# Output projection of a hybrid encoder: residual loaded by column group, the MLP's operand sums made by row tile

**Profile.** How to read it: one execution, slowest core, us unless ns; L and a number is a source line. 1 busy time by engine, 2 the same in 40 slices (tenths; PEclk the granted TensorE clock), 3 DMA queues, 4 the chain that set the end, 5 groups by cost and what they waited for, 6 DMA issues and landing times.

```text
span 2140.2 us, 32925 instructions; the slowest of 8 cores (2135.4 to 2140.2 us)
## 1 busy us (share of the span) xinstructions
PE 1958.7 (92%) x11144; PEld 983.2 (46%) x11144; DVE 1065.9 (50%) x1800; ACT 700.1 (33%) x1221; POOL 96.3 (5%) x183
## 2 busy tenths in 40 slices
PE   4999898989998879999995969999999999999994
PEld 3895444444555444444442424444444444444441
DVE  3444656553333444444421355555555555555557
ACT  4553445442444442222210243222222222222223
POOL 2000000000000000000000000000000000000000
PEclk9999999999999989999998979999999999999997
DMA  8541131423211444444358213444444444444433
GB/s 198 139 118 30 31 60 30 72 38 74 44 40 28 85 71 83 78 85 89 60 96 218 39 22 55 84 79 79 83 86 79 80 79 79 80 80 84 85 78 157
DMA packets 28955, 169.91 MB, mean 79 GB/s; under 512 B 3840, under 2 KB 3840, under 8 KB 15104
## 3 DMA queue, kind: packets, MB, share of 16 engines
q0 software_dynamic: 24480, 146.81, 38.0%
q1 hardware_dynamic: 4320, 21.01, 2.7%
HBM read 289.44 MB, written 8.39 MB: 139 GB/s over the span
## 4 chain that ended last, share of the span: by engine, by line
PE 81%; DVE 6%; DMA 5%; issue 4%; ACT 2%; another core or an unknown queue 1%; DVEq 0%; SPq 0%; ACTq 0%; POOL 0%; POOLq 0%
PE psum L752 27%; PE psum L826 20%; PE psum L518 7%; PE psum L503 7%; PE psum L783 5%; PE psum L485 5%; PE psum L513 4%; PE psum L813 3%; DMA arena<-xw 2%; DMA arena<-w_up 1%; DVE arena L1289 1%; DMA arena<-seen 1%; PE psum L655 1%; PE psum L472 1%
## 5 line engine op out<-in xcount | busy, mean ns | idle before, releaser
L752 PE MATMUL psum<-arena 128*128 128x512 bf16 x2688 | 631.3, 382 | 15.0 <-DVE arena L1423 12.6
L826 PE MATMUL psum<-arena 128*128 128x512 bf16 x2048 | 478.0, 380 | 3.9 <-DMA arena<-w_down 3.9
L1544 DVE TENSOR_TENSOR arena<-arena,psum 128x512 f32<-128x512 f32 x512 | 343.6, 686 | 210.2 <-PE psum L826 205.3
L752 PEld LDWEIGHTS psum<-arena 128*128 128x128 bf16 x2688 | 263.9, 98 | 336.5 <-issue 24.3
L826 PEld LDWEIGHTS psum<-arena 128*128 128x128 bf16 x2048 | 200.8, 98 | 247.0 <-issue 6.6
L503 PE MATMUL psum<-arena 128*128 128x512 bf16 x1024 | 239.9, 390 | 0.0
L518 PE MATMUL psum<-arena 128*128 128x512 bf16 x640 | 147.7, 386 | 14.5 <-ACT arena L1033 9.0
L503 PEld LDWEIGHTS psum<-arena 128*128 128x128 bf16 x1024 | 100.2, 100 | 118.0 <-issue 12.5
L813 PE MATMUL psum<-arena 128*128 128x512 bf16 x512 | 117.3, 391 | 25.6 <-DVE arena L1505 23.8
L783 PE MATMUL psum<-arena 128*128 128x512 bf16 x512 | 120.9, 379 | 1.3 <-ACT arena L1044 1.3
L485 PE MATMUL psum<-arena 128*128 128x256 bf16 x1024 | 116.7, 276 | 1.2 <-ACT arena L878 1.2
(11 more groups left out here) (173 smaller groups left out, 1674.4 us busy)
## 6 DMA issues: line engine op xcount, KB each, us to landing
arena<-w_up POOLq DMA_DIRECT2D x32, 1024.0 KB, 12.2
arena<-w_down POOLq DMA_DIRECT2D x64, 512.0 KB, 6.7
arena<-xw POOLq DMA_DIRECT2D x16, 1024.0 KB, 7.9
arena<-w_gate POOLq DMA_DIRECT2D x16, 1024.0 KB, 10.1
arena<-w_rec POOLq DMA_DIRECT2D x8, 1536.0 KB, 12.9
arena<-w_qk POOLq DMA_DIRECT2D x8, 1024.0 KB, 10.2
arena<-w_br POOLq DMA_DIRECT2D x16, 512.0 KB, 7.5
arena<-w_out POOLq DMA_DIRECT2D x4, 2048.0 KB, 27.5
```

What stands on the lines that cost most here:

```text
L752: ins = pe.matmul(bank, lhsT=lhs[:, k, :], rhs=rhs[:, k, :], start=first and k == 0, stop=k == 7, skip_group_check=not first)
L826: ins = pe.matmul(B[5 + n % 3], lhsT=hid[fb % 2][:, k, tt * 128:(tt + 1) * 128], rhs=wdn[cg][:, k, :], start=k == 0, stop=k == 3)
L1544: dve.tensor_tensor(out=hv, in0=hv, in1=B[5 + DOWN_AT[fb, tt, cg] % 3], op=ALU.add).then_inc(md.inc("d", fb, tt, cg), 1)
```

**Starting point.**

- time, median of 3 runs: 2142.36 us (2141.63 to 2145.73)
- the profiled execution's own time: 2141.98 us
- its span, slowest core: 2140.2 us
- TensorE busy: 1958.7 us (92%)
- VectorE busy: 1065.9 us (50%)
- ScalarE busy: 700.1 us (33%)
- granted TensorE clock, mean of the cores: 0.969 to 0.974
- residual loads (`xw` on SyncE's queue): 8 of 1024 KB, median 60.3 us to landing
- `w_out` loads 1 to 3: 2048 KB each, median 31.6 us to landing

**Task.**

```python
merged = gate_a * (y_a @ w_branch_a) + gate_b * (y_b @ w_branch_b)
h = x + merged @ w_out                      # 2048 x 2048, the output projection
u = rms_norm(h, norm_mlp_w)                 # over the 2048 columns of a row
h = h + square(relu(u @ w_up)) @ w_down     # 2048 -> 8192 -> 2048
return rms_norm(h, norm_final_w)
```

**Change tried.** The order of products becomes: column groups 0 and 1 for all rows; group 2 for rows 0 to 3; group 3 for rows 0 to 3 with turns between; then groups 2 and 3 for each row tile from 4 to 7. The residual is loaded in parts of 512 rows by 512 columns (1024 KB as before), those of groups 2 and 3 after the last product of group 0. `xn2`, the normed row tile, has three buffers instead of two. The sums t1 to t4 lie where MG was, and are made 128 rows at a time after each turn of rows 4 to 7; the weight sums of the first MLP pair are made before the last product is added. On TensorE, p1 of the second MLP pair goes ahead of the last turn.

```diff
-OUT = [("o", 0, t) for t in range(8)] + [("o", c, t) for c in (1, 2, 3) for t in range(4)]
-OUT += [("o", 1, 4), ("o", 1, 5), ("T", 0), ("o", 1, 6), ("T", 1), ("o", 1, 7), ("o", 2, 4), ("T", 2), ("o", 2, 5), ("T", 3)]
-OUT += [("o", 2, 6), ("o", 2, 7)] + [("o", 3, t) for t in range(4, 8)]
+OUT = [("o", c, t) for c in (0, 1) for t in range(8)] + [("o", 2, t) for t in range(4)]
+OUT += [("o", 3, 0), ("o", 3, 1), ("o", 3, 2), ("T", 0), ("o", 3, 3), ("T", 1), ("o", 2, 4), ("T", 2), ("o", 3, 4), ("T", 3)]
+OUT += [("o", 2, 5), ("o", 3, 5), ("T", 4), ("o", 2, 6), ("o", 3, 6), ("T", 5), ("o", 2, 7), ("o", 3, 7), ("T", 6)]
+RES = [(0, 0), (0, 1), (1, 0), (1, 1), (2, 0), (3, 0), (2, 1), (3, 1)]
+PE_MLP = MLP[:2] + [("up", "p1", 1)] + [x for x in MLP[2:] if x != ("up", "p1", 1)]
...
-        xn2 = [at(x * KB, [2048], BF16) for x in (1, 203)]
-        TM_ = [at(103 * KB + 8192 * i, [8, 512], BF16) for i in range(4)]
+        xn2 = [at(x * KB, [2048], BF16) for x in (1, 199, 203)]
+        TM_ = [MG[:, 8 * (i % 2):8 * (i % 2) + 8, 512 * (i // 2):512 * (i // 2) + 512] for i in range(4)]
...
-                for tt in range(8):
-                    if tt == 4:
+                for i, (cg, th) in enumerate(RES):
+                    if i == 1:
                         sp.wait_ge(*gp.at("a1", 15))
-                    sp.dma_start(out=hres[:, tt, :], in_=xw[1024 + tt * 128:1024 + (tt + 1) * 128, :]).then_inc(hl[tt].inc(), 16)
+                    elif i == 4:
+                        sp.wait_ge(*op_.at("o", 0, 7))
+                    src = xw[1024 + 512 * th:1536 + 512 * th, cg * 512:(cg + 1) * 512].rearrange("(t p) c -> p t c", p=128)
+                    sp.dma_start(out=hres[:, 4 * th:4 * th + 4, cg * 512:(cg + 1) * 512], in_=src).then_inc(hl[i].inc(), 16)
...
-                turn_rows(4)
-                for n, item in enumerate(MLP):
-                    if n == 1:
-                        turn_rows(5)
-                    elif n == 2:
-                        turn_rows(6)
+                for n, item in enumerate(PE_MLP):
+                    if n == 3:
                         turn_rows(7)
...
# ScalarE
                 norm_mid(0)
                 norm_mid(1)
-                for tt in range(8):
-                    rows_in(tt)
+                norm_mid(2)
+                rows_in(0)
+                norm_mid(3)
+                rows_in(1)
+                for tt in range(2, 8):
                     if tt + 2 < 8:
+                        rows_in(tt)
                         norm_mid(tt + 2)
+                rows_in(6)
+                rows_in(7)
...
# VectorE
+                def row_sums(i):
+                    own = slice(128 * i, 128 * i + 128)
+                    last = i == 3
+                    dve.wait_ge(*oa.at("ev", 4 + i, 7))
+                    dve.wait_ge(*od.at("ev", 4 + i, 15))
+                    dve.wait_ge(*op_.at("o", 3, 4 + i))
+                    dve.tensor_tensor(out=TM_[0][:, :, own], in0=b12[:, :, own], in1=b11[:, :, own],
+                                      op=ALU.subtract).then_inc(md.inc("t1") if last else md.inc("t1", i), 1)
...
                 for item in OUT:
                     if item[0] == "T":
                         rows_in(item[1])
+                        if item[1] == 6:
+                            norm_mid(7)
+                        if item[1] >= 4:
+                            row_sums(item[1] - 4)
                         continue
...
-                    if cg == 0:
-                        dve.wait_ge(*hl[tt].at())
-                    else:
-                        dve.wait_ge(*od.at("o", cg - 1, tt))
+                    dve.wait_ge(*hl[RES.index((cg, tt // 4))].at())
                     dve.tensor_tensor(out=hv, in0=hv, in1=B[O_AT[cg, tt] % 6], op=ALU.add).then_inc(od.inc("o", cg, tt), 1)
...
+                    if (cg, tt) in ((3, 1), (3, 2), (3, 3)):
+                        norm_mid(tt - 1)
+                    elif cg == 2 and tt >= 4:
+                        norm_mid(tt - 1)
+                    if (cg, tt) == (2, 7):
+                        for name in ("s1", "s2", "s3", "s4"):
+                            up_sum(name, 0)
                 rows_in(7)
+                row_sums(3)
```

More of the change, by code:

```diff
@@ L795, in turn_rows @@
                     for k in range(16):
-                        ins = pe.transpose(out=bf(6 + k // 8)[:, k % 8 * 128:(k % 8 + 1) * 128], in_=xn2[tt % 2][:, k * 128:(k + 1) * 128],
+                        ins = pe.transpose(out=bf(6 + k // 8)[:, k % 8 * 128:(k % 8 + 1) * 128], in_=xn2[tt % 3][:, k * 128:(k + 1) * 128],
                                            identity=ident_b)
@@ L1087, in norm_mid @@
                     act.wait_ge(*od.at("o", 3, tt))
-                    if tt >= 2:
-                        act.wait_ge(*op_.at("T", tt - 2))
-                    act.activation(out=xn2[tt % 2], in_=hres[:, tt, :], func=AF.Square, accum_out=ssq2[:, tt:tt + 1]).then_inc(oa.inc("sq", tt), 1)
+                    if tt >= 3:
+                        act.wait_ge(*op_.at("T", tt - 3))
+                    act.activation(out=xn2[tt % 3], in_=hres[:, tt, :], func=AF.Square, accum_out=ssq2[:, tt:tt + 1]).then_inc(oa.inc("sq", tt), 1)
                     act.wait_ge(*oa.at("sq", tt))
@@ L1485, in norm_mid @@
                     dve.wait_ge(*od.at("r", tt))
-                    dve.tensor_scalar(out=xn2[tt % 2], in0=hres[:, tt, :], scalar1=rstd2[:, tt:tt + 1], scalar2=None, op0=ALU.mult).then_inc(od.inc("xn", tt), 1)
+                    dve.tensor_scalar(out=xn2[tt % 3], in0=hres[:, tt, :], scalar1=rstd2[:, tt:tt + 1], scalar2=None, op0=ALU.mult).then_inc(od.inc("xn", tt), 1)
                 def rows_in(tt):
@@ L1492, in rows_in, with up_sum @@
                                           scalar1=wcols[:, 16 + k:17 + k], scalar2=None, op0=ALU.mult).then_inc(od.inc("ev", tt, k), 1)
+                def up_sum(name, i):
+                    weight_sum(mp, md, name, i, WU[i % 3], wul[i % 3].at(i), SumM[i % 2])
+                def row_sums(i):
[6 more added lines that the diff above has]
+                                      op=ALU.subtract).then_inc(md.inc("t1") if last else md.inc("t1", i), 1)
+                    dve.tensor_tensor(out=TM_[2][:, :, own], in0=b22[:, :, own], in1=b12[:, :, own],
+                                      op=ALU.subtract).then_inc(md.inc("t3") if last else md.inc("t3", i), 1)
+                    dve.wait_ge(*(md.at("t1") if last else md.at("t1", i)))
+                    dve.tensor_tensor(out=TM_[1][:, :, own], in0=b22[:, :, own], in1=TM_[0][:, :, own],
+                                      op=ALU.subtract).then_inc(md.inc("t2") if last else md.inc("t2", i), 1)
+                    dve.wait_ge(*(md.at("t2") if last else md.at("t2", i)))
+                    dve.tensor_tensor(out=TM_[3][:, :, own], in0=b21[:, :, own], in1=TM_[1][:, :, own],
+                                      op=ALU.subtract).then_inc(md.inc("t4") if last else md.inc("t4", i), 1)
                 for item in OUT:
@@ L1500, in _ @@
                     dve.wait_ge(*op_.at("o", cg, tt))
-                    if cg == 0:
-                        dve.wait_ge(*hl[tt].at())
-                    else:
-                        dve.wait_ge(*od.at("o", cg - 1, tt))
+                    dve.wait_ge(*hl[RES.index((cg, tt // 4))].at())
                     dve.tensor_tensor(out=hv, in0=hv, in1=B[O_AT[cg, tt] % 6], op=ALU.add).then_inc(od.inc("o", cg, tt), 1)
[L1506 to L1520, removed]
-                rows_in(7)
[L1524 to L1538, removed]
+                    if (cg, tt) in ((3, 1), (3, 2), (3, 3)):
[5 more added lines that the diff above has]
+                            up_sum(name, 0)
+                rows_in(7)
+                row_sums(3)
                 for item in MLP:
```

**Outcome.** The edit saved 0.82% of the run time.

| | before | after |
|---|---|---|
| median time | 2143.80 us | 2126.45 us |
| ratio after to before | | 0.9918, 95% interval 0.9902 to 0.9935 |
| span of the profiled execution, slowest core | 2140.2 us | 2124.3 us |
| granted TensorE clock, cores | 0.969 to 0.974 | 0.974 to 0.980 |

What follows compares the result with a forecast made beforehand. The prediction took TensorE's path as the bound, with waits in two stretches around the output projection. Gains of 22 us at the front and 10.5 at the end sum to 32.5, giving 2110 us, range 2099 to 2125.

Steps and rivals of the forecast that it cites:

- one term of its sum: Output projection, first product to first turn: 22 us of the 32.5 us gain.
- The front: First output-projection product to first turn: 30.0 us of TensorE time lost before, 8 us left after, gain 22.
- a part of 8 us: Left at the output projection's start for 2 KB rows, engines shared with three weight loads, and earlier MLP loads.
- The end: First turn to first MLP product on a sum: 23.5 us lost before, 13 left after, gain 10.5.
- The 13: Microseconds left of 23.5 lost between first turn and first MLP product on a sum, for VectorE sums and ScalarE evictions.
- a load on VectorE that makes the turns wait: After the first turn: four sums per row tile, 0.68 us each, join evictions on VectorE per 7.8 us of TensorE work.
- The slower outcome: Residual loads: at 22.6 us a part the eighth lands at 1276.6 us, kernel about 2175 us; slower given 0.03.
- the ninth: Output projection: the ninth product has its bank at about 1119 us, just when TensorE gets there.
- the MLP's first loads start earlier: Weight loads for the MLP start earlier than before; among the reasons for leaving 8 us of the 30.0.
- The eviction of about 2 us: Rows 4 to 7 after the first turn: evictions of about 2 us a tile on VectorE, joined by the sums.

**Why the prediction was wrong.**

The direction was right: the kernel became 17.4 us faster (2143.80 to 2126.45 us). The forecast was a gain of 32.5 us, mostly at the front, and one term of its sum was mis-sized. Lost time means here what a stretch takes beyond TensorE's own work in it.

- **The front, from the first product of the output projection to the first turn, where the forecast failed.** The prediction said that if the first two residual parts land as the first two row tiles did, the output projection's products find their banks in time; it left 8 of 30.0 us of lost TensorE time. 21.8 were lost, so the front gave 8.2 us and not 22. The main cause of the shortfall is that the residual shared the DMA engines with the weights one packet for one: in 10 us, 105 residual packets beside 102 of the weights. Its rows had become 2 KB instead of 8 KB, so it moved 0.22 MB in that time instead of 0.67. Its first part was there 42.4 us after its issue, just after the weights were through, where the first row tile of the kernel before landed after 21.4 us. TensorE, with its six banks full, waited 18.9 us. With the weights issued only after the first two parts, the first part landed within 7.3 us, this wait was gone, and the kernel took 2114.84 us. The front then lost 8.0 us, but at another place: later parts came late, and the first turn waited 7.8 us.
- **What had been visible.** In the trace of the kernel before, the two queues already went through 96 and 95 packets in the same 10 us. The prediction named the shorter rows and the shared engines and priced them at a part of 8 us; it did not work out the pace of the residual's queue in packets. By an estimate from that pace, 512 packets of 2 KB at 95 in 10 us are 54 us. The 42.4 measured are fewer because the weights ended before.
- **The clock behind the wait.** After the 18.9 us wait the granted clock was 0.50 (the lower level, 1.2 GHz) from 1141 to 1146 us and 0.99 from 1146 to 1203. The 17 products behind the wait took 61.5 us instead of 58.7, so some 2.9 us of the 21.8 are clock and not wait.
- **The end, from the first turn to the first MLP product on a sum, where the size was right.** The forecast left 13 of 23.5 us; 13.2 were lost. With the residual loaded by row tile again, the end was unchanged (56.6 us) and the front lost 30.1 us, so 10 us of the gain come from the new order of products, turns and what goes with them, and 8 from the loads by part. The 13 was not added up from rows, so that it came out so near is in part luck; the waits in it are 4.3 us for the first sum, 3.9 for scalings and 2.8 for ScalarE's evictions.
- **What the end's gain comes from.** The forecast counted the sums made by row tile as a load on VectorE that makes the turns wait. The runs bear that out: with all four sums whole at the end the kernel took 2123.09 us, no slower than with the change, and the waits of 3.0 and 0.9 us ahead of two turns were gone. The sums by row tile are thus no source of the gain. What the forecast did not name is the weight sums of the first MLP pair. Before the change the first MLP product on a sum waited 12.6 us for one of them, which VectorE made behind all four sums. With the weight sums made earlier this wait was 4.3 us, and 5.1 us with the four sums whole at the end. By these rows most of the end's 10.3 us comes from there; no run made this move alone, and how the rest divides is open.
- **The slower outcome.** The prediction named a way to a slower kernel, in which the short rows take 22.6 us a part throughout. The first part took longer than that, but only while the weights were loading; alone, the short rows moved at 359 GB/s, and the second part came 3.1 us after the first.
- **Readings that were off.** With six banks it is the seventh product, and not the ninth, that first waits for the residual: TensorE stood still after six. The prediction had the MLP's first loads start earlier; the up weights were issued 50.0 us after the first product, against 40.3 before. The eviction of about 2 us that it laid on VectorE is a row of ScalarE (1.91 us); VectorE's took 1.62 us. None of these makes the 18.9 us.

**What to carry to other kernels.**

When a load is cut into shorter rows, count its pace in packets, from a stretch of the trace in which the same queues share the engines: beside a queue of long packets, the bytes of the shorter ones shrink with their length. If the short load is the one that is waited for, order the other queue behind it (here the kernel became 11.6 us faster by it), and look at once at what then travels beside the delayed load, since the wait can come back at a later part (here 7.8 us at the first turn). Spreading sums over a stretch brought nothing here, since the same engine's scalings in that stretch were what TensorE waited for. Look instead at which operation ended the wait: here it was a short weight sum (0.68 us) that stood behind four long sums (9 us) it did not need.

**What the hardware showed unexpectedly.**

The one-for-one sharing held at all three row lengths, 95 against 96 packets with 8 KB, 99 against 103 with 4 KB, 105 against 102 with 2 KB, so the residual's bytes went with its row length: 0.67, 0.41 and 0.22 MB in 10 us. And rows of 2 KB were not slow by themselves: alone they moved at 359 GB/s, where beside the weights they moved 0.22 MB in 10 us, 22 GB/s. The prediction's way to a slower kernel had counted the short rows as slow throughout.
